# Delta rule: diagonal 16x16 blocks inverted on GpSimd one head ahead, short block steps on TensorE, projections two heads ahead

## The edit

A head's A is now stored to DRAM (`d_low`), read back as 64 diagonal blocks of 16x16, one on each of 64 partitions, and GpSimd inverts these by substitution, 14 steps of two small operations. The inverses go back through DRAM (`d_inv`, whose zeros were written once) as the block-diagonal X0. This runs one head ahead. One step of products (p, xa, xb, xc) takes the blocks of 16 to 64, and two products of 64x64 for each chunk (pb, c21) join the halves. The scan no longer has w = T (k b e^g) made ahead: each chunk computes k S, VectorE forms z = v b - (b e^g) k S, and one product with the inverse gives the new values. The projections that fill the waits are those of two heads ahead, shared out by cost over 29 slots; a round -1 holds those of head 1, and VectorE's convolution taps are placed one by one. GpSimd's masks of the levels and their products go.

```diff
+        CHUNK = P * P + P
+        d_low = nc.dram_tensor("d_low", [NC * CHUNK], F32).ap()
+        d_inv = nc.dram_tensor("d_inv", [NC * CHUNK], F32).ap()
...
+        X0 = overlay("X0", "yb", 0, T)
+        blk_a, blk_t, blk_p = (overlay(n, "yb", T + i * 2 * P, 2 * P)[0:HALF] for i, n in enumerate(("blk_a", "blk_t", "blk_p")))
+        zrow = overlay("zrow", "yb", T + 6 * P, P)
...
+        G_SLOTS = ["ty", "p", "xc", "yt", "pb", "cb", "vn0", "su0"] + [f"{n}{c}" for c in range(1, NC) for n in ("ks", "vn", "su")]
+        SLOT_N = len(G_SLOTS)
+        G_PACE = {"ty": 10, "p": 5, "xc": 5, "yt": 10, "pb": 25, "cb": 12}
+        SCAN_PACE = 10
+        DVE_ROOM = {"ty": 1, "p": 0, "xc": 2, "yt": 3, "pb": 2, "cb": 2, "vn": 2, "ks": 1, "su": 1}
+        DIFF_AT, EXP_AT = ("vn3", "vn4", "vn5"), ("su5", "su6", "su7")
+        SPLIT_COST, OWN_COST = 32, 15
...
+        G_WORK = {it: gdn_units(it + 2) for it in range(-1, GH_N - 2)}
+        G_WORK[GH_N - 2], G_WORK[GH_N - 1] = GATES[:6], GATES[6:] + [f"B0_{n}" for n in range(NG)]
...
@@ block.tensor @@
+            def gram(a):
+                k_ = kT[a % 3]
+                pe.wait_ge(mixed, mix_no("k", a))
                 for j in range(2):
+                    hand(f"tk{j}.{a}", lambda bk: (pe.transpose(cols(bk, i), cols(k_, 4 * j + i), ident[:, :]) for i in range(4)))
                 for j in range(2):
+                    hand(f"kk{j}.{a}", lambda bk: (pe.matmul(cols(bk, i), cols(k_, 4 * j + i), cols(k_, 4 * j + i),
                                                              start=True, stop=True) for i in range(4)))
+            def delta_round(it):
+                h = it
+                own = it >= 0
+                if own:
+                    k_, v_, q_, kd_ = kT[h % 3], vT[h % 2], qT[h % 2], kd[h % 2]
+                    pe.wait_ge(x0_loaded, 16 * (h + 1))
                     for j in range(2):
+                        hand(f"ty{j}.{h}", lambda bk: (pe.transpose(cols(bk, i), cols(X0, 4 * j + i), ident[:, :])
+                                                       for i in range(4)))
+                fill(it, "ty")
+                if own:
+                    pe.wait_ge(mixed, mix_no("v", h))
+                    for j in range(2):
+                        hand(f"tv{j}.{h}", lambda bk: (pe.transpose(cols(bk, i), cols(v_, 4 * j + i), ident[:, :])
+                                                       for i in range(4)))
+                    pe.wait_ge(am_ready, 2 * (h + 1))
+                    for j in range(2):
+                        taken(f"ty{j}.{h}")
+                        hand(f"p{j}.{h}", lambda bk: (pe.matmul(cols(bk, i), cols(amat, 4 * j + i), cols(Y, 4 * j + i),
+                                                                start=True, stop=True) for i in range(4)))
+                fill(it, "p")
+                if own:
+                    for kind, src, held in (("xa", X0, "p"), ("xb", Wx, "xa"), ("xc", Wx, "xb")):
                         for j in range(2):
+                            taken(f"{held}{j}.{h}")
+                            hand(f"{kind}{j}.{h}", lambda bk: (pe.matmul(cols(bk, i), cols(Pp, 4 * j + i), cols(src, 4 * j + i),
+                                                                         start=True, stop=True) for i in range(4)))
+                    pe.wait_ge(mixed, mix_no("q", h))
+                    hand(f"qk.{h}", lambda bk: [pe.matmul(bk[:, 0:P], cols(k_, NC - 1), q_, start=True, stop=True)])
+                    hand(f"tq.{h}", lambda bk: [pe.transpose(bk[:, 0:P], q_, ident[:, :])])
+                fill(it, "xc")
+                if own:
+                    for j in range(2):
+                        taken(f"xc{j}.{h}")
+                        hand(f"yt{j}.{h}", lambda bk: (pe.transpose(cols(bk, i), cols(X, 4 * j + i), ident[:, :])
+                                                       for i in range(4)))
+                fill(it, "yt")
+                if own:
+                    for j in range(2):
+                        taken(f"yt{j}.{h}")
+                    hand(f"pb.{h}", lambda bk: (
+                        pe.matmul(bk[0:HALF, c * HALF:(c + 1) * HALF], amat[HALF:P, c * P:c * P + HALF],
+                                  Y[HALF:P, c * P + HALF:(c + 1) * P], start=True, stop=True) for c in range(NC)))
+                if h + 1 < GH_N:
+                    gram(h + 1)
+                fill(it, "pb")
+                if own:
+                    taken(f"pb.{h}")
+                    hand(f"c21.{h}", lambda bk: (
+                        pe.matmul(bk[0:HALF, c * HALF:(c + 1) * HALF], X[0:HALF, c * P:c * P + HALF],
+                                  p21[:, c * HALF:(c + 1) * HALF], start=True, stop=True) for c in range(NC)))
+                fill(it, "cb")
                 for c in range(NC):
+                    if c:
+                        if own:
+                            taken(f"su{c - 1}.{h}")
+                            hand(f"ks{c}.{h}", lambda bk: [pe.matmul(bk[:, 0:P], cols(k_, c), Sst[c % 2], start=True, stop=True)])
+                        fill(it, f"ks{c}")
+                    if own:
                         if c:
+                            pe.wait_ge(z_ready, (NC - 1) * h + c)
+                        else:
+                            taken(f"c21.{h}")
+                            taken(f"tv0.{h}")
+                            taken(f"tv1.{h}")
+                        z_ = zrow if c else cols(vb, 0)
+                        hand(f"vn{c}.{h}", lambda bk: [pe.matmul(bk[:, 0:P], cols(Y, c), z_, start=True, stop=True)])
+                    if c == 0 and it >= 1:
+                        rows_back(h - 1)
+                    fill(it, f"vn{c}")
+                    if own:
+                        taken(f"vn{c}.{h}")
+                        if c == 0:
+                            taken(f"tk0.{h}")
+                            taken(f"tk1.{h}")
+                        hand(f"su{c}.{h}", lambda bk: [pe.matmul(bk[:, 0:P], cols(kd_, c), vnew[c % 2], start=True, stop=True)])
+                        if c == NC - 1:
+                            pe.wait_ge(qg_ready, h + 1)
+                            hand(f"ot.{h}", lambda bk: (pe.matmul(bk[:, 0:P], a, b, start=s, stop=not s) for a, b, s in (
+                                (qg, Sst[c % 2], True), (dec2[h % 3], vnew[c % 2], False))))
+                    fill(it, f"su{c}")
...
@@ block.tensor, of what is taken out @@
-                    pe.wait_ge(am_ready, 5 * h + S + 2)
                     for j in range(2):
-                        taken(f"y{j}.{h}" if S == 1 else f"yt{S - 1}_{j}.{h}")
-                        hand(f"p{S}_{j}.{h}", lambda bk: (pe.matmul(cols(bk, i), cols(aml[S % 2], 4 * j + i), cols(Y, 4 * j + i),
-                                                                    start=True, stop=True) for i in range(4)))
-                    fill(f"l{2 * S - 1}", 0)
-                    for kind, src, held in (("xa", X, "p"), ("xb", Wx, "xa"), ("xc", Wx, "xb")):
                         for j in range(2):
-                            taken(f"{held}{S}_{j}.{h}")
-                            if S == 1 and kind == "xa":
-                                pe.wait_ge(x0_ready, 2 * h + j + 1)
-                            a, b = (src, Pp) if (S, kind) == (3, "xc") else (Pp, src)
-                            hand(f"{kind}{S}_{j}.{h}", lambda bk: (pe.matmul(cols(bk, i), cols(a, 4 * j + i), cols(b, 4 * j + i),
-                                                                             start=True, stop=True) for i in range(4)))
-                        if kind == "xc":
-                            fill(f"l{2 * S - 1}", 1)
-                    for j in range(2 if S < 3 else 0):
-                        taken(f"xc{S}_{j}.{h}")
-                        hand(f"yt{S}_{j}.{h}", lambda bk: (pe.transpose(cols(bk, i), cols(X, 4 * j + i), ident[:, :])
-                                                           for i in range(4)))
-                    fill(f"l{2 * S}")
-                for j in range(2):
-                    taken(f"xc3_{j}.{h}")
-                    hand(f"w{j}.{h}", lambda bk: (pe.matmul(cols(bk, i), cols(kbe, 4 * j + i), cols(Y, 4 * j + i),
...
-                    def new_values(bk):
-                        yield pe.matmul(bk[:, 0:P], cols(Y, c), cols(vb, c), start=True, stop=(c == 0))
                         if c:
-                            yield pe.matmul(bk[:, 0:P], cols(wtn, c), Sst[c % 2], start=False, stop=True)
-                    if c % 4 == 0:
-                        taken(f"w{c // 4}.{h}")
-                    if c:
-                        taken(f"su{c - 1}.{h}")
-                    hand(f"vn{c}.{h}", new_values)
...
@@ block.vector @@
+                        bk = four(look(dve, f"p{j}.{h}"))
+                        give(f"p{j}.{h}", dve.tensor_tensor(half(Pp, j), bk, repeat(step_mask[:, :], 4), ALU.mult))
...
+                    for kind, dst in (("xa", Wx), ("xb", Wx), ("xc", X)):
```

(96 more changed lines are left out.)

## What the kernel has to compute

```python
def gated_delta_chunked(q, k, v, g, beta, S0):
    ...
    gc = jnp.cumsum(g, axis=-1)
    decay = jnp.where(tril, jnp.exp(jnp.where(tril, diff, 0.0)), 0.0)
    kb = k * beta[..., None]
    A = jnp.where(strict, jnp.einsum('bnhid,bnhjd->bnhij', kb, k) * decay, 0.0)
    rhs = jnp.concatenate([v * beta[..., None], kb * jnp.exp(gc)[..., None]], axis=-1)
    sol = lax.linalg.triangular_solve(A + jnp.eye(C, dtype=A.dtype), rhs, left_side=True, lower=True)
    u, w = sol[..., :dv], sol[..., dv:]
    ...
    def step(S, inp):
        v_new = u_i - jnp.einsum('bhcd,bhde->bhce', w_i, S)
        o_i = jnp.einsum('bhcd,bhde->bhce', qg_i, S) + jnp.einsum('bhij,bhje->bhie', aqk_i, v_new)
        S = S * dch_i[..., None, None] + jnp.einsum('bhcd,bhce->bhde', kd_i, v_new)
        return S, o_i
```

## Baseline

| | |
|---|---|
| measured time, median of 3 | 1400.38 us (1398.96 to 1401.55) |
| the profiled execution: its span, slowest core | 1398.1 us |
| the 8 cores | 1384.5 to 1398.1 us |
| TensorE, VectorE, ScalarE, GpSimd busy | 93%, 49%, 32%, 14% |
| delta stage, as read from windows of the trace | some 115 to 700 us, about 73 us a head |
| TensorE busy in 140 to 640 us | 91.6 to 94.7 of each 100 us, granted clock 0.95 to 1.00 |
| VectorE busy in the same windows | 55.7 to 63.9 of each 100 us |
| in one scan step at 365 us | product pair 0.38 to 0.46 us, ScalarE's copy of it 0.28 us, VectorE's 0.29 us |
| longest waits of TensorE, 60 to 860 us | 15.0 us in all for the scaled rows (L682), 9.7 us for the state (L662) |

### Its profile

The page is one execution under the profiler, slowest core; times in us unless marked ns, Lnnn a source line. Parts: engine busy times, 40 slices in busy tenths (PEclk is TensorE's granted clock), DMA queues, the critical chain, the costliest instruction groups (busy, mean ns, idle before and its releaser), DMA issues.

```text
span 1398.1 us, 22930 instructions; the slowest of 8 cores (1384.5 to 1398.1 us)
## 1 busy us (share of the span) xinstructions
PE 1302.0 (93%) x9397; PEld 1253.0 (90%) x9397; DVE 690.5 (49%) x1387; ACT 449.3 (32%) x1030; POOL 194.7 (14%) x159
## 2 busy tenths in 40 slices
PE   4889999999999999989999999999997999989998
PEld 4778888888889898989999999999996889989997
DVE  3456565656565656552356666766765141131101
ACT  5442424233333324232233443344345110112101
POOL 4132121203030303020021111211110000000000
PEclk9999999999999999999999999999998999989999
DMA  7110301021101210143522223123215628968992
GB/s 184 43 48 17 90 7 43 0 76 33 47 2 47 62 46 3 39 131 91 168 61 66 71 65 95 31 65 95 55 43 161 219 94 279 289 182 250 286 289 94
DMA packets 153386, 138.78 MB, mean 99 GB/s; under 512 B 6930, under 2 KB 149595, under 8 KB 153141
## 3 DMA queue, kind: packets, MB, share of 16 engines
q1 hardware_dynamic: 153284, 137.32, 34.0%
HBM read 133.21 MB, written 4.16 MB: 98 GB/s over the span
## 4 chain that ended last, share of the span: by engine, by line
PE 79%; DVE 9%; ACT 4%; DMA 4%; issue 2%; POOL 1%; SPq 0%; DVEq 0%; ACTq 0%; POOLq 0%
PE psum L839 11%; PE psum L646 10%; PE psum L474 9%; PE psum L476 9%; PE psum L475 9%; PE psum L913 4%; PE psum L636 3%; PE psum L494 3%; PE psum L509 2%; PE psum L751 2%; DVE arena L1354 2%; PE psum L720 2%; PE psum L757 1%; DMA slab<-in_w_in 1%; PE psum L662 1%
## 5 line engine op out<-in xcount | busy, mean ns | idle before, releaser
L474 PE MATMUL psum<-xh,wh 128*128 128x346 f32 x960 | 327.8, 341 | 6.2 <-POOL wl L1855 3.8
L476 PE MATMUL psum<-xh,wl 128*128 128x346 f32 x960 | 311.2, 324 | 0.0
L475 PE MATMUL psum<-xl,wh 128*128 128x346 f32 x960 | 311.1, 324 | 0.0
L1354 DVE SCALAR_TENSOR_TENSOR arena<-psum,ct,arena 128x342 f32<-128x342 f32 (+2 forms) x408 | 222.1, 546 | 164.8 <-ACT arena L1000 153.7
L474 PEld LDWEIGHTS psum<-xh,wh 128*128 128x128 f32 x960 | 184.1, 192 | 7.6 <-POOL wl L1855 4.1
L475 PEld LDWEIGHTS psum<-xl,wh 128*128 128x128 f32 x960 | 184.0, 192 | 0.4
L476 PEld LDWEIGHTS psum<-xh,wl 128*128 128x128 f32 x960 | 183.4, 191 | 0.0
L1855 POOL TENSOR_TENSOR wl<-slab,wh 128x1024 fp32r<-128x1024 f32 x40 | 95.2, 2380 | 596.3 <-ACT wh L984 596.3
L977 ACT ACTIVATE arena<-psum 128x512 f32<-128x512 f32 (+6 forms) x198 | 89.8, 467 | 248.6 <-PE psum L636 80.2
L1543 DVE TENSOR_TENSOR arena<-arena,psum 128x512 f32<-128x512 f32 x144 | 99.2, 689 | 95.0 <-PE psum L646 95.0
L646 PE MATMUL psum<-arena 128*128 128x128 f32 x1152 | 139.8, 278 | 0.0
(11 more groups left out here) (354 smaller groups left out, 1605.8 us busy)
## 6 DMA issues: line engine op xcount, KB each, us to landing
pair<-in_w_in SPq DMA_DIRECT2D x28, 1024.0 KB, 5.9
slab<-in_w_in SPq DMA_DIRECT2D x40, 512.0 KB, 4.1
pair<-in_w_ff_up SPq DMA_DIRECT2D x16, 1024.0 KB, 6.6
pair<-in_w_ff_down SPq DMA_DIRECT2D x16, 1024.0 KB, 8.6
pair<-in_w_ssm_up SPq DMA_DIRECT2D x8, 1024.0 KB, 7.0
arena<-in_x_rows SPq DMA_DIRECT2D x2, 2048.0 KB, 14.4
arena<-d_gc SPq DMA_DIRECT2D x8, 512.0 KB, 5.9
pair<-in_w_mk SPq DMA_DIRECT2D x4, 1024.0 KB, 14.2
```

The source lines that it names most:

```text
L474: pe.matmul(out, w_hi, x_hi, start=(k == 0), stop=False)
L475: pe.matmul(out, w_hi, x_lo, start=False, stop=False)
L476: mm = pe.matmul(out, w_lo, x_hi, start=False, stop=(k == KT - 1))
L1354: ins = dve.scalar_tensor_tensor(out=dst, in0=bk[:, at_ - HALO + r:at_ - HALO + r + w], scalar=ctv[:, t, 3 + r:4 + r], in1=dst, op0=ALU.mu ...
```

## Measured

The kernel now needs 6.5% less time.

The changed kernel took 1311.43 us (median of 5 runs) and the kernel before 1401.55 us in the same series: a ratio of 0.9353, 95% interval 0.9335 to 0.9371, some 90 us less. The profiled execution has a span of 1309.2 us, against 1398.1 us.

A forecast was written before the change was run, and what follows sets the result against it. The prediction took TensorE as the limit of the delta phase, about 73 us a head and over 90% busy. 1400 us less 133 us of work plus 33 us of waits gave 1300 us, range 1270 to 1342.

The forecast's parts named there:

- Work taken away: TensorE in the delta phase: 171 us of products and transposes go, some are added, net about 133 us less, 17 us a head.
- the two steps of the inverse: Block inverse: one step of p, xa, xb, xc instead of three takes 93 and 32 us off TensorE.
- the second product for the new values: Scan: this product disappears and takes 21.7 us off TensorE.
- the new products of k and S: Scan: 56 added products at 0.243 us each, 14 us more on TensorE.
- The 64x64 products: Joining the inverse's halves: 128 added matmuls of 64 columns, taken at 0.19 us each, 24 us more on TensorE.
- Waits that come back: TensorE's new waits in the delta phase, from scan, thinner last rounds and first head: about 33 us given back altogether.
- Small stalls in the scan: Scan step of three links, each with an eviction of some 0.75 us against 0.9 us of fill: about 2 us a round.
- The 10 us of the first head: First head: round -1 has only some 30 us of work to hide the inverse, so TensorE waits 10 us once.
- thinner: The last round and the one before have less fill for TensorE's waits; no separate size given.
- The way through DRAM: Masked product to X0: GpSimd 10 us plus four transfers 20 us; with 22 us for the rest, a 52 us loop.
- the way on which I would have lost: Two transfers of 64-byte runs take 12 us or more, rounds exceed 73 us, kernel ends about 1415 us; slower 0.04.
- The round: Delta phase, the work of one head: some 54 us after 17 us less, just enough for the 52 us DRAM loop.

## Review

### Why the prediction was right, and which terms were off

**The main cause.** The kernel got faster because TensorE, which sets the time of the delta stage, has 119 us less to do there (1182.9 us busy after 1302.0 us); the way to the inverse is what gave that up, from three steps of 32 products a head to one. Two runs on another chip show it, by the mean span of cores 4 to 7, where the kernel before takes 1406 us and the changed kernel 1314 us. With the xa, xb and xc products issued three times each and nothing else changed, 83.8 us more of TensorE work made 83.9 us more of time, 1398 us, nearly that of the kernel before. With two of the three steps merely left out of the kernel before, it ran 128 us faster.

**Forecast 1300 us, measured 1311.4 us.** The direction and the mechanism held, and the time lies in the range of 1270 to 1342 us. The 11 us are on one side of the sum: the work came out 14 us less than forecast, and the waits 3 us smaller, by offsetting errors.

- *Work taken away, forecast 133 us, measured 119 us.* The prices were busy times of groups, which overlap with the next matmul. Counted from the start of each record to the next, the two steps of the inverse gave 116 us where 125 us were forecast. In the scan, the second product for the new values was put at 21.7 us and took 10.8 us; the new products of k and S, put at 14 us, took 11.8 us. So the scan gave 3 us (its first product became 4 us shorter) and not 8 us. The 64x64 products took 17 us and not 24 us. All groups that changed come to 126 us. The last 7 us weren't in the sum: the matmuls of 346 columns took 12 us longer, the gates 3 us, another group of projections 5 us less, with a mean granted clock of 0.956 after 0.972.
- *Waits that come back, forecast 33 us, measured 30 us more idle time.* The sum was close, its parts were not. Small stalls in the scan were put at 2 us a round, 16 us, from the chain of three links (k S, new values, state). Measured are 12.4 us, 2.1 us in each of six rounds, but this size was luck: 9.2 us of them are six waits of 1.5 us, in each of which a subtraction on VectorE took 2.0 us and not 0.29 us beside a GpSimd operation, which the prediction didn't have. The kernel before had 9.7 us of other waits in its scan, none over 1.0 us, which were not taken off. The 10 us of the first head were 8.5 us. Two waits were not foreseen: 21 us ahead of the first scan product of a head, where ScalarE's copy of the c21 products (the second 64x64 products) stood behind a tanh that waited for VectorE, and 21 us in the last rounds, where I had only said "thinner" and the kernel before had 5 us: eight gate weights of 1 MB through two slots, and their loads in the queue behind the inverse. Against them 13 us of waits for the scaled rows and 6 us in the first head went away, which I had not counted.
- *These two waits, tested.* With c21 evicted ahead of ScalarE's other work of the slot the kernel was 14 us faster, with gate loads an eighth in size 12 us, with both 27 us. The c21 wait was worth less than its 21 us, since 12 us of it moved to the next instructions.
- *The way through DRAM, forecast 30 us of a loop of 52, in a round of 54 us.* It takes 24 us from the store of A to X0 in place, and X0 lies ready 9 us before it is asked for. Beyond the first head it costs TensorE no wait. Blocks of 64-byte runs land in 3.8 us and are stored in 2.5 us, so the way on which I would have lost, transfers of 12 us, was far off.
- *The round, forecast 54 us, measured 55.4 to 56.7 us* in the first six rounds, 58.0 us on average with the gates. The forecast's own numbers, 73 us less 17 us, give 56 us; the prediction doesn't say how it came to 54 us, and the margin of 2 us over the loop of 52 us rested on that.

That the old order of the fill already hid the waits of a shorter inverse (TensorE's waits grew by some 4 us with two steps left out) says also what the detour costs: this incomplete inverse took 1278 us on cores 4 to 7, the changed kernel 1314 us. On core 4 of the two traces (1274.8 and 1317.3 us) the changed kernel has 18 us more of TensorE work and 25 us more of idle time. From start to start its 64x64 products take 17 us, about what the w products take in the other kernel (15 us), and its matmuls of 346 columns take 20 us more, with a granted clock in the delta stage of 0.93 after 0.96. So the detour costs mainly by its waits and by longer matmuls beside them, not by the products that it adds; no run tested this split.

### What to carry to other kernels

Where one engine sets a stage and the fill between its steps hides the waits, work taken from that engine comes back one to one. Count it from the start of each record to the next, for what goes and for what is added alike: the busy times of groups hold the overlap, most of all for short groups that stand alone. Before moving a step to an idle engine, add up the whole way there and back against the round, then look at what each in-order queue has ahead of the step's result: here the long detour made TensorE wait only in the first head, and a short copy and loads behind other work cost 21 us of waits each. Look, too, at what runs on GpSimd while VectorE does something that the next step needs. An idle gap costs more than its length when the clock falls behind it.

### What the runs showed of the hardware

- A product of 128x128x128 in float32, two records, took 0.24 us in the level pairs (139.8 us over 576) and 0.23 us with three times as many in a bank (131.3 us over 576). One that stood alone covered 0.38 us or more, but from its start to the next matmul it was 0.21 us (11.8 us over 56). A 64x64x64 product took 0.14 us (9.1 us over 64), a transpose 0.13 us (8.3 us over 64).
- After 3.1 us of idle TensorE the granted clock was 0.58 over the next 3.8 us, then 0.97 and 1.00 again.
- GpSimd's operations on 64 partitions took 0.21 to 0.25 us for 14 elements and 0.28 to 0.30 us for 56, each with a gap of about 0.1 us behind the one before. Only the first of all took longer, 1.09 us.
- VectorE can be held up by GpSimd. Four subtractions of 128x128 within SBUF, VectorE's timeline of the changed kernel:

```profile
231.44 1.26 DVE L1587 TENSOR_SCALAR arena<-arena,gh 128x128 f32<-128x128 f32 x4
...
235.65 2.94 DVE L1587 TENSOR_SCALAR arena<-arena,gh 128x128 f32<-128x128 f32 x4
```

The four took 1.26 us, and the next four 2.94 us, the first of them 1.97 us (235.65 to 237.63 us), when this GpSimd operation ran:

```profile
235.17 2.38 POOL L2001 TENSOR_TENSOR wl<-slab,wh 128x1024 fp32r<-128x1024 f32 x1 [4.39 <-ACT wh L1088]
```

The state update behind them came late, and TensorE waited 1.5 us for it. So it was in each of the six rounds in which one of the 64 subtractions met this operation: it took 1.95 to 1.99 us, and none of the others over 0.32 us. The Trainium skill, "SBUF — State Buffer", section "SBUF: two separate sides", says that VectorE and GpSimd share one pair of ports, which an operation holds to its end, and that a VectorE operation in a mode with two ports, or one with two SBUF inputs beside a GpSimd operation that reads SBUF, is shut out meanwhile. The trace agrees: GpSimd's operation had begun first, at 235.17 us, and ended at 237.55 us, and the subtraction ended at 237.63 us; in which mode it ran the trace doesn't show.
